# Own rows' second FFN: the place of a step's transposes, and of its values' splits, among the weight pieces of the next inner product

### What does this kernel compute?

```python
def swiglu(h, wg, wu, wd):
    return (jax.nn.silu(h @ wg) * (h @ wu)) @ wd
...
        x = x + 0.5 * mod_x[8] * swiglu(modulated_norm(x, norm_ffn2[l], mod_x, 6), ffn2_wg[l], ffn2_wu[l], ffn2_wd[l])
    return rmsnorm(x, norm_final)
```

### What was edited?

In the FFN loop the transposes of step i stand between the two pieces of the inner product of step i+1, and on ScalarE and VectorE the splits of the turned values stand between the splits of the two inner pieces of step i+2. The last step, which has no following inner product, keeps its order.

```diff
-        def split_hi(act, n):
-            for q in pieces_of[n] if n < len(chunks) else ():
+        def split_hi(act, n, some=slice(None)):
+            for q in pieces_of[n][some] if n < len(chunks) else ():
...
-        def split_lo(dve, n):
-            for q in pieces_of[n] if n < len(chunks) else ():
+        def split_lo(dve, n, some=slice(None)):
+            for q in pieces_of[n][some] if n < len(chunks) else ():
...
                 if i + 2 < FF:
-                    split_hi(act, gu_at[i + 2])
+                    split_hi(act, gu_at[i + 2], slice(0, 1))
                 act.wait_ge(a_turned, i + 1)
                 if i >= 2:
                     act.wait_ge(used, last(down_at[i - 2]))
                 act.copy(ah[:, i % 2], ps[:, 2 + i % 2, 0:H].rearrange("p (t q) -> p t q", q=P)).then_inc(a_hi, 1)
+                if i + 2 < FF:
+                    split_hi(act, gu_at[i + 2], slice(1, 2))
...
                 if i + 2 < FF:
-                    split_lo(dve, gu_at[i + 2])
+                    split_lo(dve, gu_at[i + 2], slice(0, 1))
                 dve.wait_ge(a_hi, i + 1)
                 dve.tensor_tensor(al[:, i % 2], ps[:, 2 + i % 2, 0:H].rearrange("p (t q) -> p t q", q=P),
                                   ah[:, i % 2].bitcast(F32), ALU.subtract).then_inc(a_lo, 1)
+                if i + 2 < FF:
+                    split_lo(dve, gu_at[i + 2], slice(1, 2))
...
-            def token_rows(n, outs, lhs):
+            def token_rows(n, outs, lhs, between=None):
 
                 for j, q in enumerate(pieces_of[n]):
+                    if j and between:
+                        between()
                     pe.wait_ge(lo_done, q + 1)
...
-            def inner(i):
+            def inner(i, between=None):
                 if i >= 2:
                     pe.wait_ge(a_ready, i - 1)
-                token_rows(gu_at[i], [ps[:, i % 2]] * 2, turned_rows)
-
-            pe.wait_ge(lo_turned, 4)
-            inner(0)
-            for i in range(FF):
-                if i + 1 < FF:
-                    inner(i + 1)
+                token_rows(gu_at[i], [ps[:, i % 2]] * 2, turned_rows, between)
+
+            def turn_a(i):
                 pe.wait_ge(a_ready, i + 1)
                 if i >= 2:
                     pe.wait_ge(a_lo, i - 1)
                 for t in range(2):
                     mm = pe.transpose(ps[:, 2 + i % 2, t * P:(t + 1) * P], a[:, i % 2, t * P:(t + 1) * P], k.ident[:])
                 mm.then_inc(a_turned, 1)
+
+            pe.wait_ge(lo_turned, 4)
+            inner(0)
+            for i in range(FF):
+                if i + 1 < FF:
+                    inner(i + 1, lambda: turn_a(i))
+                else:
+                    turn_a(i)
                 pe.wait_ge(a_lo, i + 1)
                 q = pieces_of[down_at[i]][0]
                 pe.wait_ge(lo_done, q + 1)
```

### What does the profiler show before the change?

The page is one execution under the profiler, slowest core; times in us unless marked ns, Lnnn a source line. Parts: engine busy times, 40 slices in busy tenths (PEclk is TensorE's granted clock), DMA queues, the critical chain, the costliest instruction groups (busy, mean ns, idle before and its releaser), DMA issues. The chain is left out here.

```text
span 2168.4 us, 27110 instructions; the slowest of 8 cores (2154.3 to 2168.4 us)
## 1 busy us (share of the span) xinstructions
PE 1814.4 (84%) x11369; PEld 1510.8 (70%) x11369; DVE 1109.9 (51%) x1882; ACT 617.0 (28%) x912; POOL 132.3 (6%) x116
## 2 busy tenths in 40 slices
PE   5999999999999999999988699964168787755786
PEld 2588888888887888888876488762057777644565
DVE  4743443444534434438611256528956666435665
ACT  3611111021111110214412311144244444314554
POOL 0400000000000000000000000002411211001000
PEclk8999999999999999999999899957579999878899
DMA  9331131122221312301111321110000000039692
GB/s 294 109 117 60 57 107 59 68 88 78 88 70 66 118 59 68 97 30 36 44 59 49 106 70 36 68 73 0 0 2 2 2 2 2 6 111 336 230 297 93
DMA packets 43257, 176.39 MB, mean 81 GB/s; under 512 B 6112, under 2 KB 9984, under 8 KB 35712
## 3 DMA queue, kind: packets, MB, share of 16 engines
q1 hardware_dynamic: 43136, 174.66, 24.2%
HBM read 169.10 MB, written 5.54 MB: 81 GB/s over the span
## 5 line engine op out<-in xcount | busy, mean ns | idle before, releaser
L166 PE MATMUL ffn_ps<-h_lo,ffn_w_hi 128*128 128x512 f32 (+1 forms) x1184 | 418.8, 354 | 3.1 <-DVE ffn_w_lo L613 3.1
L167 PE MATMUL ffn_ps<-h_hi,ffn_w_lo 128*128 128x512 f32 (+1 forms) x1184 | 418.0, 353 | 0.0
L168 PE MATMUL ffn_ps<-h_hi,ffn_w_hi 128*128 128x512 f32 (+1 forms) x1184 | 417.5, 353 | 0.0
L166 PEld LDWEIGHTS ffn_ps<-h_lo,ffn_w_hi 128*128 128x128 f32 x1184 | 224.9, 190 | 34.3 <-DVE ffn_w_lo L613 3.4
L168 PEld LDWEIGHTS ffn_ps<-h_hi,ffn_w_hi 128*128 128x128 f32 x1184 | 224.6, 190 | 30.5
L167 PEld LDWEIGHTS ffn_ps<-h_hi,ffn_w_lo 128*128 128x128 f32 x1184 | 224.7, 190 | 30.3 <-issue 0.2
L743 DVE TENSOR_TENSOR ffn_a_whole<-ffn_a_whole,ffn_ps 128x512 f32<-128x512 f32 (+1 forms) x66 | 39.5, 599 | 351.2 <-PE ffn_ps L168 350.0
L756 DVE SCALAR_TENSOR_TENSOR first<-ffn_ps,gate,first 128x512 f32<-128x512 f32 (+1 forms) x264 | 170.5, 659 | 87.1 <-PE ffn_ps L168 87.0
L166 PE MATMUL ffn_ps<-ffn_a_lo,ffn_w_hi 128*128 128x512 f32 (+1 forms) x528 | 189.7, 359 | 19.2 <-DVE first L756 19.0
L167 PE MATMUL ffn_ps<-ffn_a_hi,ffn_w_lo 128*128 128x512 f32 (+1 forms) x528 | 188.1, 356 | 0.0
L168 PE MATMUL ffn_ps<-ffn_a_hi,ffn_w_hi 128*128 128x512 f32 (+1 forms) x528 | 188.0, 356 | 0.0
(11 more groups left out here) (388 smaller groups left out, 3204.7 us busy)
## 6 DMA issues: line engine op xcount, KB each, us to landing
ffn_raw<-in_w_ffn_dram SPq DMA_DIRECT2D x66, 512.0 KB, 4.7
first<-in_w_gu_dram SPq DMA_DIRECT2D x17, 1024.0 KB, 6.2
ffn_squares<-in_w_ada_late_dram SPq DMA_DIRECT2D x32, 512.0 KB, 3.7
row<-in_w_ada_late_dram SPq DMA_DIRECT2D x32, 512.0 KB, 3.7
ada_ada_w<-in_w_ada_dram SPq DMA_DIRECT2D x6, 2048.0 KB, 19.1
projection_raw<-in_w_rw_dram SPq DMA_DIRECT2D x15, 512.0 KB, 5.2
first<-in_w_gate_dram SPq DMA_DIRECT2D x6, 1024.0 KB, 18.8
first<-in_w_down_dram SPq DMA_DIRECT2D x6, 1024.0 KB, 6.7
```

The source lines that it names most:

```text
L166: pe.matmul(out, whi, alo, start=start, stop=False)
L167: pe.matmul(out, wlo, ahi, start=False, stop=False)
L168: return pe.matmul(out, whi, ahi, start=False, stop=stop)
```

### What were the times without the change?

| | before |
|---|---|
| time, median of 3 runs | 2173.66 us (2173.43 to 2175.52) |
| profiled execution, its own time | 2170.2 us |
| its span, slowest core (core 6) | 2168.4 us |
| spans of the 8 cores | 2154.3 to 2168.4 us |
| mean granted TensorE clock of the cores | 0.928 to 0.931 |
| TensorE, VectorE, ScalarE busy | 84%, 51%, 28% of the span |

### What did the forecast say?

TensorE's idle time before the down products was taken to lie on the path that sets the end: 18.7 - 1.2 = 17.5 us go, so 2173.7 - 17.5 = 2156.2 us, range 2152.5 to 2163.

### Did it help?

The kernel now needs 0.95% less time.

The changed kernel takes 2155.21 us (median of four executions; before, timed beside it, 2174.59 us): 19.4 us less. The ratio is 0.9905, with a 95% interval of 0.9879 to 0.9932; it leaves out one slow execution of the changed kernel, of 2213.07 us, in which the cores of one die had a granted clock of 0.88 to 0.89. The profiled execution took 2155.39 us; its slowest core is core 0, with a span of 2153.6 us.

What follows compares the result with a forecast made beforehand.

Steps and rivals of the forecast that it cites:

- the values' transposes and splits fit under the second half of the next inner product: Second FFN loop: transposes to down product, 2.03 us before, fit under 12 matmuls of about 2.8 us.
- VectorE's work in a step: Second FFN loop: three weight splits of 2.29 us and two short ones, about 7.4 us, still fit in a step.
- a step becomes 8.85 us: Second FFN loop: an even step of 10.50 us loses its 1.65 us of empty time, becoming about 8.85 us.
- only the last step keeps a wait, 1.2 us: Last FFN step: with no following inner product, it keeps about 1.2 us of the 18.7 us total wait.
- the transfers trail but do not bind: Weight loads: 355 GB/s needed at 8.85 us a step; transfers trail by a few microseconds near the end at most.
- The slower side of the prediction: Weight reads on all eight cores sink to 257 GB/s: 12.2 us a step, kernel near 2183 us; slower given 0.03.

### Why was the prediction right, and which of its terms were not?

The prediction was 2156.2 us, and 2155.21 us was measured. The main cause is shown: in the loop of the second FFN, TensorE waited 18.7 us in eleven steps for the low split of a step's values (silu times up, what the down product works on), and now waits 3.2 us; the steady step fell from 10.51 to 8.59 us. The mechanism was right; that the total came within 1 us is in part luck, as two of its terms missed by about the same amount in opposite directions.

*That the values' transposes and splits fit under the second half of the next inner product* held (they are done 1.04 us before the down product), and both halves of the change are needed for it. With the transposes moved alone the step stayed at 10.51 us; with the order of the splits alone it was 9.78 us; with both it is 8.59 us. The reason lies in VectorE's queue. It takes its instructions in order. Before the change the 0.42 us low split of the values stood there behind a 2.29 us weight split, which waited for ScalarE to split the same piece high, and that could only start once the inner product's first half had freed a buffer. In the step of before whose down product starts at 2078.63 us (core 6), two rows of ScalarE are these, the weight split high and the values' split high:

```profile
2074.01 1.91 ACT L2213 CAST own_w_hi<-first 128x2048 fp32r<-128x2048 f32 x1 [0.89 <-PE own_ps L168]
2077.02 0.37 ACT L2266 CAST own_a_hi<-own_ps 128x256 fp32r<-128x256 f32 x1 [1.10 <-PE own_ps L2390]
```

The weight split on VectorE ran from 2075.95 to 2078.24 us. The values' high split was done at 2077.39 us, and their low split started at 2078.16 us. With the transposes moved and that one swap on VectorE, ScalarE as before, the steps were 8.56 to 8.63 us: all of the gain. With the swap on ScalarE alone, the weight split on VectorE came later still, and the step was 11.0 us or more. The Trainium skill, "TensorE: Matmul & The Clock Gate", section "Architectural detail: the array is 16× 32×32, not 1× 128×128", says of the queues of ScalarE (ACT) and VectorE (DVE) "ACT/DVE are strict FIFO"; the traces agree: the values' split ran only once the weight split ahead of it had. VectorE's work in a step, put at about 7.4 us, is 7.7 us by its rows (three splits of 2.29 us and two operations of 0.42 us), which still fits.

*That a step becomes 8.85 us* missed: it is 8.59 us. The prediction took off the 1.65 us of idle time that the profile shows. A stall costs more than that. Against the step of 8.59 us without one, 0.92 us of idle time cost 1.19 us, 1.65 cost 1.92, and 2.14 cost 2.42: 0.27 us more for each stall, about 2.4 us for the nine that vanished. The rows show where it lies. Before the change the transposes ahead of the stall count 0.38 us as busy, while without a stall the next matmul starts 0.14 us behind them. With the transposes moved, the matmul ahead of a stall counts 0.39 us instead of the usual spacing of 0.23, and the first one behind it is 0.34 us from the next.

*That only the last step keeps a wait, 1.2 us* was too good by 2.0 us. The last down product waits 1.91 us: after the last inner product the values are formed, its own weights are split high (1.90 us) and low (2.29 us), and the values' low split stands behind those. Nothing in the change touches that chain; the wait was 1.00 us before and grew because the down product ahead of it no longer waits 0.92 us. And the first step keeps 1.3 us: there the values' low split still stands behind two weight splits that VectorE runs back to back. So 15.5 us of idle time went, not 17.5.

These two misses, 2.0 us too much and 2.4 us too little, nearly cancel, which is luck. A third term was not seen: on three of the eight cores before, core 6 among them, TensorE ran at half speed for a few microseconds behind the first wait, of 3.55 us, and the step there took 12.04 us, where others took 10.51. After, no core had this; it was worth 1.5 us on those cores. From the start of the first inner product to the start of the last down product core 6 went from 117.05 to 98.03 us, and core 0, which had not had the drop, from 115.97 to 98.19 us: 19.0 and 17.8 us less; over the eight cores it is 17.8 to 19.6 us. How much of the 19.4 us measured lies outside the loop is not resolved: the interval of the ratio allows 14.8 to 26.3 us in all. The two profiled spans differ by only 14.8 us, as core 0 after began this loop at 2042.82 us and core 6 before at 2038.74 us.

*That the transfers trail but do not bind* held, more narrowly than it was put. A step of 8.59 us needs 3 x 1.049 MB, 366 GB/s; the queue was busy 99% of the loop and moved 334. A load landed 12.2 us after its issue instead of 6.1, yet ScalarE, which reads the loads first, waited for none on any core. What fits this is that the loop ended before the buffers filled ahead were used up: with five buffers instead of seven ScalarE waited 11.9 us for transfers on the slowest core, and two steps there grew to 10.02 and 9.50 us. The prediction read 320 to 360 GB/s for stretches in which the queue was never empty; the slices of before in which it was at least 90% busy reach from 287 to 405 and average 331 GB/s, close to the 334 then measured. The Trainium skill, "HBM Reference", section "Specifications (TRN2)", gives about 358 GB/s as a core's share when both cores of a domain stream; by that figure too the loop, at 366, asks for more than it can have for long, and the measured 334 agrees; shorter stretches go above the figure (392 GB/s over 10 us on one core with five buffers). The slower side of the prediction, reads sinking to 257 GB/s, did not come.

### What carries over to other kernels?

When a short operation on the critical path waits, look at what stands ahead of it in its engine's queue before moving its producer: here the producer's move was worth nothing until the consumer's queue was reordered, and one swap on one engine then brought 1.9 us a step. A stall is worth more than its idle time, here by 0.27 us at each of three sizes, so many short stalls weigh more than the idle column says. Once they are gone, compare the bytes of a step with what the queue moves: a loop can run above its transfers' rate for as long as the buffers filled ahead last. By an estimate from these numbers, a longer loop would be held at about 3.15 MB / 334 GB/s, 9.4 us a step; no run here has one.

### What did the runs show of the hardware that was not expected?

The clock did not follow the length of a wait alone. With a wait of 2.13 us before each down product, one step of core 6 had a stretch of matmuls 0.43 us apart instead of 0.23 (the 1.2 GHz level in place of 2.4; granted clock of the step 0.86, 12.54 us), and the next, behind the same wait, none (1.00, 11.02 us). Behind the first wait of before, 3.5 us on every core, three cores had such a stretch and five had not.

With only the split order changed, cores 0 and 1 ran nearly the whole loop at a granted clock of 0.81, with a step of 10.92 us where the other cores took 9.78, at the same 0.92 us wait. The stretch 2070 to 2080 us, first of core 0, then of core 6 (2066 to 2076 us):

```profile
2070.00:2080.00 10.00, 9.08 (x36) 7.33 (x35) 6.53 (x6) 6.17 (x5) 0.00 (x0) 0.81 0.84 286
```

```profile
2066.00:2076.00 10.00, 8.88 (x39) 7.01 (x39) 7.60 (x6) 6.30 (x6) 0.00 (x0) 1.00 0.92 319
```

Cores 2 and 3 of the same die had 1.00 in that stretch. With the transposes moved and only ScalarE's order changed it was cores 2 to 5, two of each die: from 2075 to 2150 us their mean granted clock was 0.74 to 0.76, and most of their steps took 11.78 or 13.1 us at a wait of 1.77 us. With the whole change all eight cores had 1.00 in the steady loop. What held the slower cores back the runs do not show.
